# Differential heads: another order of the last steps, and sums of squares in high and low part

## The edit

Squares are written a second time by ScalarE, rounded to fp32r (`square_high`, `sqs`); GpSimd subtracts that from the float32 squares (`square_low`); the sum is then two fp32r matmuls with rounded ones. This is done for queries and keys of heads 1 to 7 and for the outputs of heads 0 to 6. In the lists of the engines, a head's output sum, its first and second sum and its turns stand in other places; VectorE's `diff_mix` and `gate_to` come after `diff_pt_lo`; and ScalarE's `ahead(key)` after the squares.

```diff
             def subln(j):
+                if j < 7:
+                    pe.wait_ge(s.ones_done, 2)
+                    pe.wait_ge(s.sq_lo, 3 * j + 4 if j < 6 else 21)
+                    total(("sub", j), [sqs[:, 0, 0, :], sqs[:, 0, 1, :]], ones_r)
+                    return
                 pe.wait_ge(s.of_copied, j + 1)
                 total(("sub", j), [rs], ones)
+
+            def head_squares(j, i):
+                pe.wait_ge(s.ones_done, 1)
+                pe.wait_ge(s.sq_lo, 3 * j + 2 if i else max(3 * j, 1))
+                total(("dns", 2 * j + 2 + i), [sqs[:, i, 0, :], sqs[:, i, 1, :]], blocks_r)
...
                     diff_scores(j, tt)
-                    if tt in (1, 2) and j < 7:
-                        pe.wait_ge(s.squared, 4 + 2 + 2 * j + tt)
-                        total(("dns", 2 * j + 1 + tt), [norms[:, tt - 1, :]], blocks)
-                    if tt < 3 and 4 * j + tt > 0:
+                    if tt == 2 and j > 0:
+                        subln(j - 1)
+                    if tt in (1, 2):
                         diff_turn(4 * j + tt - 1)
+                    if tt == 1 and j < 7:
+                        head_squares(j, 0)
                     pieces(fill, at + half, 2)
-                    if tt == 3:
+                    if tt == 2 and j < 7:
+                        head_squares(j, 1)
+                    if tt in (0, 3) and 4 * j + tt > 0:
                         diff_turn(4 * j + tt - 1)
                     if tt == 1 and j > 0:
                         diff_values(j - 1)
                     pieces(fill, at + half + 2, half - 2)
-                    if tt == 1 and j > 0:
-                        subln(j - 1)
...
+            def square_low(n, which, src):
+                pool.wait_ge(s.sq_hi, n)
+                pool.tensor_tensor(sqs[:, which, 1, :], src, sqs[:, which, 0, :].bitcast(F32), ALU.subtract).then_inc(s.sq_lo, 1)
+                pool.wait_ge(s.sq_lo, n)
...
+            def square_high(i):
+
+                act.activation(sqs[:, i, 0, :], qf[:, i, :], ACT.Square).then_inc(s.sq_hi, 1)
...
                 act.activation(rs, ps[7][:], ACT.Square).then_inc(s.of_copied, 1)
+                if j < 7:
+                    act.activation(sqs[:, 0, 0, :], ps[7][:], ACT.Square).then_inc(s.sq_hi, 1)
...
-                        raw_q(key, tt, Q1 + 3 * j + 3)
+                        raw_q(key, tt, Q1 + 3 * j + 3, False)
                         banks.wait_empty(act, key)
                         square_q(tt)
+                        square_high(tt)
+                        ahead(key)
...
                         split_queries(j + 1)
-                    if tt == 3 and j > 0:
-                        diff_mix(j - 1)
...
-                    if tt == 3 and j < 7:
-                        gate_to(("dg", j), gj[:], False)
                     if tt == 2:
                         conv(4, j)
                     if u_ > 0:
                         diff_pt_lo(u_ - 1)
+                    if tt == 3 and j > 0:
+                        diff_mix(j - 1)
+                        dve.wait_ge(s.mixed, j)
+                    if tt == 3 and j < 7:
+                        gate_to(("dg", j), gj[:], False)
```

More of the change, by code:

```diff
@@ L140 @@
     "qn_done": "queries and keys normalised", "of_copied": "squares of a differential head's output",
+    "ones_done": "block pattern and ones rounded", "sq_hi": "squares: hi", "sq_lo": "lo",
     "x1_done": "tiles of block 1's result", "conv_done": "chunks convolved", "ln_centred": "chunks less their mean",
@@ L337, in build @@
             [("u", [P, C, PAD + S], F32)])
-        cos, sin, gzb, rot, sel, x, xT, kd, y = shared([("cos", [P, S], F32), ("sin", [P, S], F32), ("gzb", [P, 4, S], F32),
+        cos, sin, gzb, rot, sel, x, xT, kd, sqs, y = shared([("cos", [P, S], F32), ("sin", [P, S], F32), ("gzb", [P, 4, S], F32),
                                                ("rot", [P, P], F32), ("sel", [P, 8, P], BF16)],
                                               [("x", [P, T, D], F32)],
-                                              [("xT", [P, C, S], F32)], [("kd", [P, 2, 2, S], F32R)],
+                                              [("xT", [P, C, S], F32)], [("kd", [P, 2, 2, S], F32R), ("sqs", [P, 2, 2, S], F32R)],
                                               [("y", [P, C, S], F32)])
@@ L346, in build @@
         ident_b = sb("ident_b", [P, P], BF16)
-        dist, slopes, blocks, xk = shared([("dist", [P, S], F16), ("slopes", [P, 8, P], F16), ("blocks", [P, P], F32)],
-                                          [("xk", [P, 2, 2, MEM], F32R)])
+        dist, slopes, blocks, blocks_r, _, _, ones_r, xk = shared(
+            [("dist", [P, S], F16), ("slopes", [P, 8, P], F16), ("blocks", [P, P], F32), ("blocks_r", [P, P], F32R)],
+            [("dist_too", [P, S], F16), ("slopes_too", [P, 8, P], F16), ("ones_r", [P, P], F32R)],
+            [("xk", [P, 2, 2, MEM], F32R)])
         vt = sb("vt", [P, VT_COLS])
@@ L962, in _ @@
             pool.dma_start(x1_scratch, x[:]).then_inc(s.x1_out, 16)
+            def square_low(n, which, src):
+                pool.wait_ge(s.sq_hi, n)
+                pool.tensor_tensor(sqs[:, which, 1, :], src, sqs[:, which, 0, :].bitcast(F32), ALU.subtract).then_inc(s.sq_lo, 1)
+                pool.wait_ge(s.sq_lo, n)
+            for j in range(8):
+                if j < 7:
+                    square_low(max(3 * j, 1), 0, norms[:, 0, :])
+                if j > 0:
+                    square_low(3 * j + 1 if j < 7 else 21, 0, rs)
+                if j < 7:
+                    square_low(3 * j + 2, 1, norms[:, 1, :])
             pool.wait_ge(s.v_lo, 13)
@@ L1396, in _ @@
             dv_copy(2, 0)
+            act.wait_ge(s.tables_in, 16 * 5)
+            act.activation(blocks_r[:], blocks[:], ACT.Copy).then_inc(s.ones_done, 1)
             roots_of(*((("dns", i), norms[:, i, :], HD) for i in range(2)))
+            act.wait_ge(s.ones_done, 1)
+            act.activation(ones_r[:], ones[:], ACT.Copy).then_inc(s.ones_done, 1)
             dv_copy(2, 1)
```

## The program it belongs to

```python
q = rms_norm_2(q.reshape(B, S, H, 2, d), qn_g)      # H = 8, d = 64: means of squares over 64 features
k = rms_norm_2(k.reshape(B, S, H, 2, d), kn_g)
...
s = jnp.einsum("bhmqd,bhmkd->bhmqk", qblk, kt).astype(jnp.float32) * scale
s = s + bias[None, :, None]
s = jnp.where(dist >= 0, s, -jnp.inf)
p = jax.nn.softmax(s, axis=-1)
a = (p[:, :, 0] - lam * p[:, :, 1]).astype(vt.dtype)
return jnp.einsum("bhqk,bhkd->bhqd", a, vt)
...
o = rms_norm_2(o, subln_g) * (1.0 - lambda_init)    # mean of squares over 128 features
o = o.reshape(B, S, DIFF_WIDTH) * jax.nn.silu(gate)
return o @ w_proj
```

## Where the time went without the edit

| What | Value |
|---|---|
| Time, median of 3 | 1284.99 us (1281.69 to 1285.34) |
| The profiled execution's own time | 1289.19 us |
| Its span | 1287.4 us |
| TensorE busy over the span | 1215.9 us (94%) |
| VectorE, ScalarE, GpSimd busy | 867.2 us (67%), 604.0 us (47%), 63.9 us (5%) |
| Mean granted TensorE clock | 0.973 |
| Granted clock, 713 to 720 us and 720 to 727 us | 0.76 and 1.00 |
| Turns of a head | at about 696.2 (tt = 2), 706.6 (tt = 3), 715.9 (tt = 0), 726.5 us (tt = 1) |

### Its profile

How to read it: one execution, slowest core, us unless ns; L and a number is a source line. 1 busy time by engine, 2 the same in 40 slices (tenths; PEclk the granted TensorE clock), 3 DMA queues, 4 the chain that set the end, 5 groups by cost and what they waited for, 6 DMA issues and landing times. The chain is left out here.

```text
span 1287.4 us, 17196 instructions
## 1 busy us (share of the span) xinstructions
PE 1215.9 (94%) x6530; PEld 1027.2 (80%) x6530; DVE 867.2 (67%) x1433; ACT 604.0 (47%) x1085; POOL 63.9 (5%) x62
## 2 busy tenths in 40 slices
PE   5999999998889999999999989999999899999998
PEld 5998888886689997777777766788887688788888
DVE  5887666757747246777977796588777668763341
ACT  6644364544546455664666455332564321752230
POOL 2039000000000000000000000000000000000001
PEclk9989999999989999999999999999999899999999
DMA  9965222110055322122112213223321422332211
GB/s 356 357 226 169 73 66 66 53 47 17 23 218 202 99 83 73 42 66 82 66 33 66 82 49 131 78 87 103 94 66 50 146 67 99 98 99 98 99 66 50
DMA packets 34290, 130.24 MB, mean 101 GB/s; under 512 B 4000, under 2 KB 4256, under 8 KB 33696
## 3 DMA queue, kind: packets, MB, share of 16 engines
q1 hardware_dynamic: 30672, 111.69, 26.2%
q0 software_dynamic: 3248, 17.14, 3.6%
q10 hardware_dynamic: 288, 0.31, 0.1%
HBM read 122.83 MB, written 6.29 MB: 100 GB/s over the span
## 5 line engine op out<-in xcount | busy, mean ns | idle before, releaser
L433 PE MATMUL bank<-hl,wh 128*128 128x512 f32 x880 | 365.7, 416 | 8.0 <-ACT th L1062 5.3
L434 PE MATMUL bank<-hh,wl 128*128 128x512 f32 x880 | 348.6, 396 | 0.0
L435 PE MATMUL bank<-hh,wh 128*128 128x512 f32 x880 | 348.6, 396 | 0.0
L1015 ACT ACTIVATE wh<-raw 128x1024 fp32r<-128x1024 f32 x187 | 192.1, 1054 | 205.3 <-PE bank L435 193.1
L1647 DVE TENSOR_TENSOR wl<-raw,wh 128x1024 fp32r<-128x1024 f32 x187 | 227.0, 1239 | 85.4 <-ACT wh L1015 84.6
L433 PEld LDWEIGHTS bank<-hl,wh 128*128 128x128 f32 x880 | 168.9, 192 | 46.9 <-issue 13.2
L435 PEld LDWEIGHTS bank<-hh,wh 128*128 128x128 f32 x880 | 168.6, 192 | 37.4
L434 PEld LDWEIGHTS bank<-hh,wl 128*128 128x128 f32 x880 | 169.0, 192 | 35.2 <-issue 4.4
L2078 DVE SCALAR_TENSOR_TENSOR ca<-u,vt,ca 128x512 f32<-128x512 f32 x232 | 157.9, 745 | 0.0
L433 PE MATMUL bank<-wl,hh 128*128 128x256 f32 (+1 forms) x352 | 101.8, 289 | 3.1 <-DVE hl L2333 2.4
L434 PE MATMUL bank<-wh,hl 128*128 128x256 f32 (+1 forms) x352 | 100.0, 284 | 0.0
(11 more groups left out here) (315 smaller groups left out, 1971.7 us busy)
## 6 DMA issues: line engine op xcount, KB each, us to landing
raw<-in_chunks SPq DMA_DIRECT2D x195, 512.0 KB, 3.7
ada_a<-in_chunks SPq DMA_DIRECT2D x8, 512.0 KB, 12.8
ada_b<-in_chunks SPq DMA_DIRECT2D x8, 512.0 KB, 12.8
x<-in_x POOLq DMA_DIRECT2D x4, 512.0 KB, 10.7
mem_scratch<-kvm POOLq DMA_DIRECT2D x1, 2048.0 KB, 8.2
x<-in_x POOLq DMA_DIRECT2D x1, 2048.0 KB, 9.5
x_scratch<-x POOLq DMA_DIRECT2D x1, 2048.0 KB, 6.6
kvm<-mem_scratch POOLq DMA_DIRECT2D x1, 2048.0 KB, 8.7
```

The costliest lines, as they stand in the source:

```text
L433: pe.matmul(o, a[0], b[1], start=start, stop=False, **kw)
L434: pe.matmul(o, a[1], b[0], start=False, stop=False, **kw)
L435: return pe.matmul(o, a[0], b[0], start=False, stop=stop, **kw)
L1015: act.activation(wh[:, SLOT[nxt]], raw[:, RAW_SLOT[nxt]], ACT.Copy).then_inc(s.w_hi, 1)
```

## Expected

VectorE's chain was to set the head's period after a new wait at tt = 1. About 5 us saved in six heads and 3 us in the first and last gave 1277 us, range 1264 to 1286 us.

## On the chip

Run time went up by 1.0%.

The changed kernel takes 1298.01 us (median of four runs, 1293.94 to 1300.97) against 1284.15 us for the kernel before (with one run more than in the table above). The ratio is 1.0104, with a 95% interval of 1.0079 to 1.0129: 1.0% slower. The profiled execution took 1300.97 us with a span of 1299.2 us, 11.8 us more than the 1287.4 us of before.

What follows compares the result with a forecast made beforehand.

Steps and rivals of the forecast that it cites:

- Twenty-one fp32 sums become pairs of fp32r matmuls and save 9.8 us of TensorE: TensorE, differential heads: two fp32r matmuls take about 0.45 us against 0.92 us for an fp32 sum; 21 x 0.47 = 9.8 us.
- The wait at tt = 0 goes: TensorE's transposes of a head's last row tile: wait and slow matmuls behind it should go, over 3 us a head.
- a new wait of about 3 us: TensorE's turn at tt = 1: it comes about 4 us earlier, VectorE's chain about 1.1 us later, against 2.1 us of slack.
- 0.5 to 1.4 us a head stay as a gain: Differential heads, with VectorE's chain setting the period: this much a head remains saved, about 5 us in six heads.
- GpSimd slows VectorE somewhat: VectorE's chain to the turn at tt = 1: GpSimd lengthens it, with no size given in the main forecast.
- The delay through the roots: VectorE's chain: about 1.1 us later, since a head's second sum waits for two pieces and the roots with it.
- the slow clock behind the new wait: TensorE after the turn at tt = 1: a slow clock expected behind the new wait, with no size given.
- 3 us from the first and last head: First and last differential heads: a gain of 3 us, beside about 5 us in six heads.
- The way to the other side: GpSimd's three subtractions a head contend inside VectorE's chain: 2 us a head, 14 us against 8, 1291 us; slower: chance 0.12.

## Looking back

### Why the prediction was wrong

The prediction was 1277 us, faster by 0.6%; the kernel took 1298.01 us, slower by 1.0% (ratio 1.0104, 1.0079 to 1.0129).

**The main cause.** The four turns of a head, the transposes of its probabilities, share PSUM bank 6, which VectorE frees for each of them. The new order moved TensorE's wait for the bank from the turn at tt = 0 to the turn at tt = 1. There it stands behind VectorE's whole chain of a head, and work that could have filled it stands behind it: two pieces, as before, and now the head's first sum too. The new order with the old fp32 sums took 1299.09 us. With the turn at tt = 1 put behind that sum and the two pieces, and nothing else changed, the kernel took 1280.20 us, 17.8 us less.

Point by point:

- *Twenty-one fp32 sums become pairs of fp32r matmuls and save 9.8 us of TensorE.* The sum did shrink, from 0.92 to about 0.5 us. But TensorE's own work did not set the end of a head: with the new sums and their GpSimd subtractions alone, in the old order, the kernel took 1289.07 us, 0.4% slower than before. In the new order the cheaper sums were worth 9.5 us (1299.09 us with fp32 sums, 1289.57 us with the new sums and GpSimd's subtraction cut to 8 columns), as they shorten VectorE's way there.
- *The wait at tt = 0 goes.* It went (2.46 us to none). It was worth nothing: with that turn put back, TensorE waits 0.77 us there, and the kernel takes 1297.19 us.
- *TensorE comes about 4 us earlier to the turn at tt = 1 and finds a new wait of about 3 us, with a slow clock behind it; VectorE's chain then sets the head's period.* This mechanism was right. TensorE came 3.7 us earlier, and the wait is 3.5 to 3.8 us in full heads, and 5.0 us in the last head.
- *0.5 to 1.4 us a head stay as a gain, 5 us in six heads.* This is the step that failed. Full heads got longer instead, for example 43.84 us against 42.85, which is the least of them (up to 2.9 us). Two terms were mis-sized. First, VectorE's chain frees the bank 2.3 us later, where the forecast was 1.1 us and "GpSimd slows VectorE somewhat", without a number: one GpSimd subtraction of 128x512 a head stretches three VectorE subtractions on the path from 3.49 to 4.56 us. With GpSimd's subtraction cut to 8 columns the kernel took 1289.57 us, so it costs 8.4 us. The delay through the roots, forecast at 1.1 us, measured 0.9. So the wait used up nearly all of TensorE's lead (0.2 us of it was left). Second, the slow clock behind the new wait was named but given no price. From the turn at tt = 1 to the next tt = 2 TensorE took 12.39 us, against 11.23 us before, although at the full clock the stretch is now 0.4 us shorter. In the kernel with 8 columns the same stretch took 10.84 us in a head whose granted clock stayed at 1.00, and 12.39 us in the next, at 0.96: the slow clock costs about 1.6 us. The kernel before paid it too, behind its wait at tt = 0 (granted clock 0.51 from 589.0 to 592.4 us), so the change moved this cost and didn't remove it. The head at 1.00 lasted 41.2 us, 1.6 us less than before: with both terms gone, the gain is there.
- *3 us from the first and last head.* By tt = 2 of head 0 the kernel was 1.1 us ahead, but the end of the stage lost 3.8 us: VectorE frees the last head's probabilities later, and TensorE waits 3.82 us for them instead of 1.42.
- *The way to the other side, contention at 2 us a head, 1291 us.* The mechanism was there, with about half that price; the time went beyond it because the order alone loses as much as the whole change.

The Trainium skill, "SBUF — State Buffer", section "Who interferes with whom", says that a VectorE instruction with two SBUF inputs contends with a GpSimd instruction that reads SBUF, and that one of the two waits while the other holds the shared pair. The weight subtraction has two SBUF inputs. The traces agree in kind and nearly in size: the GpSimd subtraction took 1.26 us in the head shown (1.29 us where VectorE was idle), and VectorE's three subtractions lost 1.07 us beside it, some 0.2 us less than GpSimd's whole time.

What stays open: the 1.6 us of the slow clock are read from the traces, and no run changed the clock alone. The later places of VectorE's mix and gate and of ScalarE's rounding of the next weight chunk were not tried by themselves. Neither was a kernel with the turn at tt = 1 later and GpSimd's work off VectorE's path, nor the cheaper sums in the old order without GpSimd's work.

### What to carry to other kernels

Before relieving a wait, follow the resource behind it (here one bank that four turns share) to its next user, and measure that user's slack: here it had 2.1 us in one head and 2.7 us in another, and the relief (3.7 us) and the longer chain (2.3 us) took away more than that. A wait also brings a price behind it, here about 1.6 us of slow clock, which belongs in the sum. A loop of two engines is as long as the way out plus the way back, so work that doesn't need the result belongs between the last hand-over and the wait, which here was worth 17.8 us, nearly half of it slow clock. Work on an idle engine isn't free if it lengthens the busy one's, as here from 3.49 to 4.56 us: check what runs beside it in the same microseconds.

### What was not expected of the hardware

- In the kernel with the later turn, the two waits of a head, 0.7 to 0.95 us and 0.8 us, left the granted clock at 1.00 in the four full heads from 523 to 686 us. In the changed kernel, a single wait of 3.53 us was followed by matmuls at half the rate: those of 128x512 started 0.43 us apart instead of 0.23 us, at a granted clock of 0.50 (601 to 604 us). That is the lower of the two levels, 1.2 GHz against 2.4. The Trainium skill, "TensorE: Matmul & The Clock Gate", section "What's actually happening", names these two levels.
- Nearly the same wait does not always bring the lower clock. In the kernel whose GpSimd subtraction covers 8 columns, one head had a wait of 2.52 us and a granted clock of 1.00 throughout; the next had 2.75 us and 0.96, and lasted 43.0 us instead of 41.2. In the kernel with the turn at tt = 0 back in its old place, one head kept 1.00 even behind a wait of 3.51 us. The windows of these heads, two of the first kernel and then one of the second (length; busy us and instructions of TensorE's matmuls, its weight loads, VectorE, ScalarE and GpSimd; granted clock, DMA share, GB/s):

```profile
565.00:606.00 41.00, 37.92 (x188) 30.79 (x188) 33.69 (x61) 26.73 (x48) 0.61 (x3) 1.00 0.19 64
606.00:649.00 43.00, 39.69 (x190) 32.04 (x189) 33.36 (x60) 26.74 (x48) 0.87 (x3) 0.96 0.19 62
```

```profile
608.97:651.57 42.60, 38.06 (x190) 30.97 (x188) 34.67 (x60) 26.71 (x48) 4.14 (x3) 1.00 0.20 63
```
